# Token tiles as 32-wide blocks, and four wide products for the eight sample states

**Trace summary.** One profiled execution on the slowest core, in us unless ns is written; L12 is line 12 of the kernel. 1 busy time (PEld: TensorE's weight loads), 2 busy tenths in 40 slices (PEclk: granted clock), 3 DMA queues, 4 the chain that ended last, 5 costly groups with the idle time before them and its releaser, 6 DMA issues. The chain is left out here.

```text
span 1139.1 us, 22001 instructions
## 1 busy us (share of the span) xinstructions
PE 1125.9 (99%) x8411; PEld 1108.5 (97%) x8411; DVE 775.7 (68%) x1153; ACT 433.2 (38%) x877; POOL 550.3 (48%) x535
## 2 busy tenths in 40 slices
PE   8999999999999999999999999999999999999996
PEld 7889999999999999999999999999999999999996
DVE  4356556556465675789777776777877777877856
ACT  6322422313224442643333333335552443544414
POOL 0144233253150431044242322322999899999992
PEclk9999999999999999999999999999999999999999
DMA  6432331331411232254435344437962544464314
GB/s 206 136 104 84 95 109 55 107 102 48 121 58 58 59 121 82 75 177 149 150 124 179 118 149 149 135 136 262 330 195 76 172 150 136 144 187 149 94 39 149
DMA packets 162521, 147.21 MB, mean 129 GB/s; under 512 B 8029, under 2 KB 124997, under 8 KB 162431
## 3 DMA queue, kind: packets, MB, share of 16 engines
q1 hardware_dynamic: 157335, 142.79, 39.2%
q10 hardware_dynamic: 5096, 3.20, 0.9%
HBM read 101.77 MB, written 44.20 MB: 128 GB/s over the span
## 5 line engine op out<-in xcount | busy, mean ns | idle before, releaser
L1977 PE MATMUL pair<-m_hi,dn_hi 128*128 128x258 f32 (+2 forms) x896 | 255.6, 285 | 0.7 <-DVE a L1737 0.3
L1977 PE MATMUL pair<-b_hi,up_hi 128*128 128x258 f32 x896 | 253.7, 283 | 0.0
L1978 PE MATMUL pair<-b_lo,up_hi 128*128 128x258 f32 x896 | 253.6, 283 | 0.0
L1978 PE MATMUL pair<-m_lo,dn_hi 128*128 128x258 f32 (+2 forms) x896 | 253.5, 283 | 0.0
L1979 PE MATMUL pair<-m_hi,dn_lo 128*128 128x258 f32 (+2 forms) x896 | 253.3, 283 | 0.0
L1979 PE MATMUL pair<-b_hi,up_lo 128*128 128x258 f32 x896 | 252.3, 282 | 0.0
L1769 PE MATMUL pair<-x_hi,w_both 128*128 128x344 f32 (+2 forms) x576 | 188.3, 327 | 0.1
L1771 PE MATMUL pair<-x_hi,w_both 128*128 128x344 f32 (+2 forms) x576 | 184.5, 320 | 0.0
L1770 PE MATMUL pair<-x_lo,w_both 128*128 128x344 f32 (+2 forms) x576 | 184.1, 320 | 0.0
L1737 DVE TENSOR_TENSOR hid<-pair,hid 128x516 f32<-128x516 f32 (+2 forms) x194 | 124.7, 643 | 77.1 <-PE pair L1979 75.0
L1977 PEld LDWEIGHTS pair<-m_hi,dn_hi 128*128 128x128 f32 x896 | 168.9, 188 | 2.3 <-issue 1.2
(11 more groups left out here) (214 smaller groups left out, 2065.9 us busy)
## 6 DMA issues: line engine op xcount, KB each, us to landing
m_raw<-m_dram SPq DMA_DIRECT2D x56, 516.0 KB, 4.9
m_dram<-hid SPq DMA_DIRECT2D x64, 258.0 KB, 3.7
up_raw<-w_up_dram SPq DMA_DIRECT2D x32, 512.0 KB, 4.9
dn_raw<-w_down_dram SPq DMA_DIRECT2D x128, 128.0 KB, 2.4
w_raw<-w_in_dram SPq DMA_DIRECT2D x27, 512.0 KB, 3.6
m_dram<-hid SPq DMA_DIRECT2D x16, 774.0 KB, 3.9
h_dram<-hid SPq DMA_DIRECT2D x8, 516.0 KB, 3.1
h_in<-h_dram SPq DMA_DIRECT2D x16, 258.0 KB, 6.1
```

The costliest lines, as they stand in the source:

```text
L1977: m_.matmul(to, shs[k], mhs[k], start=STARTS[i] and k == 0, stop=False, skip_group_check=more)
L1978: m_.matmul(to, shs[k], mls[k], start=False, stop=False, skip_group_check=more)
```

**Starting point.**

| | us |
|---|---|
| time, median of 3 | 1140.71 |
| the profiled execution's own time | 1140.91 |
| its span | 1139.1 |
| TensorE matmul busy | 1125.9 (99%) |
| VectorE busy | 775.7 (68%) |
| ScalarE busy | 433.2 (38%) |
| GpSimd busy | 550.3 (48%) |
| mean granted TensorE clock | 0.998 |

**Reference program.**

```python
z = rmsnorm(h, norm_mix) @ w_in                 # 1024 -> 3584, cut into u, c, b, q, k, v, g
y_conv = b_gate * causal_conv3(c_gate * u_in)   # depthwise, width 3
S = gamma * S_prev + k^T v                      # per head 128 x 128, one state per sample
o = q @ S                                       # 8 samples: 8 vectors, 8 states
y_ret = head_rmsnorm(o) * silu(g)
h = h + concat(y_conv, y_ret) @ w_out
h = h + square(relu(rmsnorm(h, norm_mlp) @ w_up)) @ w_down
```

**Patch.** Six of the nine token tiles (2 to 7) aren't turned by TensorE. Four DMAs for each fetch the tile from the input in runs of 32 floats, so that 32 by 32 blocks lie where they belong, and one VectorE transpose of 32 by 32 blocks finishes it into `hid`. ScalarE then copies the high part from there and VectorE subtracts. The rows are still loaded as before too, for the sum of squares.

In a head, the eight states are copied to a rounded high part (ScalarE) and a low part (VectorE), and the queries are written as 8 high and 8 low columns. In the middle of column tile 13 four products of 512 columns move all states past the 16 query columns; before VectorE reads column tile 14 it picks the diagonal blocks in eight dependent operations, and behind column tile 14 one small product adds the high and low rows and turns them. The steps that used the old result move two or three column tiles later.

```diff
+BLK = range(2, XT - 1)
...
+            def load_blocks(i):
+
+                if i >= BLK[2]:
+                    sp.wait_ge(turned, i - BLK[2] + 1)
+                rows = xp[P * i:P * i + P, :].rearrange("(j b) (k q a) -> q b k j a", b=SQ, q=4, a=SQ)
+                for q in range(4):
+                    sp.dma_start(x_blk[i % 2][SQ * q:SQ * q + SQ, :, :, :], rows[q]).then_inc((sq_moved, kB_moved)[i % 2], 16)
...
             load_x(1)
+            load_blocks(2)
+            load_blocks(3)
             load_x(2)
             for i in range(3, XT):
                 load_x(i)
+                if i + 1 in BLK:
+                    load_blocks(i + 1)
...
+                if i in BLK:
+                    act.wait_ge(turned, i - BLK[0] + 1)
+                    s.activation(x_hi[:, :, c0:c1], hid[:, :, c0:c1], ACT.Copy).then_inc(xhi_done, 2)
+                    return
...
+                            act.wait_ge(rot_added, 6 * h + 6)
+                            s.activation(s_hi[:, :, :], state[:, :, :], ACT.Copy).then_inc(state_dec, 1)
...
+                if i in BLK:
+                    dve.wait_ge(xhi_done, 2 * i + 2)
+                    d.tensor_tensor(x_lo[:, :, c0:c1], hid[:, :, c0:c1], x_hi[:, :, c0:c1], ALU.subtract).then_inc(xlo_done, 2)
+                    return
...
+            def x_turn(i):
+
+                c0, c1 = tok(i)
+                dve.wait_ge((sq_moved, kB_moved)[i % 2], 64 * ((i - BLK[0]) // 2 + 1))
+                d.transpose(hid[:, :, c0:c1].rearrange("p k (j b) -> p k j b", b=SQ), x_blk[i % 2][:, :, :, :]).then_inc(turned, 1)
...
-                        if j == 15:
+                        if j == 14:
+
+                            dve.wait_ge(smp_done, 3 * h + 1)
+                            for b in range(SAMPLES):
+                                part = QS_B[0:2 * SAMPLES, b // 4, P * (b % 4):P * (b % 4) + P]
+                                if b == 0:
+                                    mine(d.tensor_scalar(o_ext[0:2 * SAMPLES, :], part, fold[:, b:b + 1], None, ALU.mult))
+                                else:
+                                    ins = d.scalar_tensor_tensor(out=o_ext[0:2 * SAMPLES, :], in0=part, scalar=fold[:, b:b + 1], in1=o_ext[0:2 * SAMPLES, :], op0=ALU.mult, op1=ALU.add)
+                                    if b < SAMPLES - 1:
+                                        mine(ins)
+                            ins.then_inc(masked, 1)
+                        if j == 16:
...
+                        if j == 12:
+
+                            dve.wait_ge(rot_added, 6 * h + 6)
+                            qs = q_rot[:, PROMPT:COLS]
+                            mine(d.tensor_copy(q_ext[:, 0:SAMPLES], qs))
+                            d.tensor_tensor(q_ext[:, SAMPLES:2 * SAMPLES], qs, q_ext[:, 0:SAMPLES], ALU.subtract)
+                            dve.wait_ge(state_dec, 2 * h + 2)
+                            d.tensor_tensor(s_lo[:, :, :], state[:, :, :], s_hi[:, :, :], ALU.subtract).then_inc(state_new, 1)
...
-                if i + 2 < XT:
+                if i + 2 < XT and i + 2 not in BLK:
                     transposes(i + 2)
...
+                        if j == 13:
+                            def middle():
+                                pe.wait_ge(state_new, 2 * h + 2)
+                                for hb in range(2):
+                                    m_.matmul(QS_B[0:2 * SAMPLES, hb, :], q_ext[:, :], s_hi[:, 4 * hb:4 * hb + 4, :].rearrange("p b e -> p (b e)"),
+                                              start=True, stop=False, skip_group_check=True)
+                                    ins = m_.matmul(QS_B[0:SAMPLES, hb, :], q_ext[:, 0:SAMPLES], s_lo[:, 4 * hb:4 * hb + 4, :].rearrange("p b e -> p (b e)"),
+                                                    start=False, stop=True, skip_group_check=True)
+                                ins.then_inc(smp_done, 1)
...
-                        if j == 12:
-
-                            pe.wait_ge(state_new, h + 1)
-                            pe.wait_ge(rot_added, 6 * h + 6)
-                            for b in range(SAMPLES):
-                                ins = m_.matmul(SMP_B[:, b:b + 1], state[:, b, :], q_rot[:, PROMPT + b:PROMPT + b + 1], start=True, stop=True)
-                            ins.then_inc(smp_done, 1)
...
+                        if j == 14:
+
+                            pe.wait_ge(masked, 9 * h + 9)
+                            m_.matmul(SMP_B[:, 0:SAMPLES], o_ext[0:2 * SAMPLES, :], fold, start=True, stop=True).then_inc(smp_done, 1)
```

More of the change, by code:

```diff
@@ L176 @@
 ENDS = ((0, META, 0), (PROMPT, COLS, META))
+BLK = range(2, XT - 1)
+TURN0 = len(BLK)
+MOVED0 = 64 * len(BLK) // 2
 def program(nc, io):
@@ L242, in program @@
         c_rows = at("c_rows", [CH], F32, r1)
+        x_blk = [at(f"x_blk{i}", [KT, 4, SQ], F32, t + 3 * W4 + XT * P * 4 + 4096 * i) for i in range(2)]
         k_tok = at("k_tok", [CHUNKS, P], F32, w + 3 * 4096)
@@ L254, in program @@
         prm = at("prm", [PROWS], F32, region(4 * PROWS))
-        small = at("small", [104], F32, region(416))
+        small_at = region(416)
+        small = at("small", [104], F32, small_at)
         eps = small[:, 0:1]
@@ L259, in program @@
         k_smp = small[:, 58:66]
+        fold = small[0:2 * SAMPLES, 88:88 + SAMPLES]
+        q_ext = at("q_ext", [2 * SAMPLES], F32R, small_at + 4 * 72)
+        s_hi = at("s_hi", [SAMPLES, P], F32R, r1)
+        o_ext = at("o_ext", [P], F32, r1 + 4096)
+        s_lo = at("s_lo", [SAMPLES, P], F32R, t + 3 * W4 + XT * P * 4 + 4096)
         ssq_f, std_f, rstd_f = small[:, 96:98], small[:, 100:102], small[:, 102:104]
@@ L352, in program @@
         O_B, SC_B, KT_B, S_B, SMP_B = bank[3:8]
+        QS_B = pair[2]
         XT_B = [(bank[3], bank[4]), (bank[5], bank[6])]
@@ L458, in _ @@
         def _(sp):
+            def load_blocks(i):
[4 more added lines that the diff above has]
+                    sp.dma_start(x_blk[i % 2][SQ * q:SQ * q + SQ, :, :, :], rows[q]).then_inc((sq_moved, kB_moved)[i % 2], 16)
             def load_x(i):
                 if i >= 3:
-                    sp.wait_ge(xlo_done, 2 * (i - 2))
+                    if i - 3 < BLK[0]:
+                        sp.wait_ge(xlo_done, 2 * (i - 2))
                     sp.wait_ge(ssqx_done, i - 2)
@@ L501, in turn_first @@
             def turn_first(h):
-                sp.wait_ge(turned, 3 * h + 1)
+                sp.wait_ge(turned, TURN0 + 3 * h + 1)
                 sp.dma_start(kA_dram, kA_sq[:, :]).then_inc(sq_moved, 16)
             def turn_rest(h):
-                sp.wait_ge(sq_moved, 176 * h + 16)
+                sp.wait_ge(sq_moved, MOVED0 + 176 * h + 16)
                 sp.dma_start(k_meta[0:META, :].rearrange("r (b s) -> r b s", s=SQ),
@@ L512, in turn_rest @@
                     sp.dma_start(kA_sq[SQ * j:SQ * j + SQ, SQ:SQ + CH].rearrange("r (b x) -> r b x", b=4), kA_dram[:, SQ + P * j:SQ + P * j + P].rearrange("(b r) x -> r b x", b=4)).then_inc(sq_moved, 16)
-                sp.wait_ge(turned, 3 * h + 2)
+                sp.wait_ge(turned, TURN0 + 3 * h + 2)
                 sp.dma_start(kB_dram, kB_sq[:, :]).then_inc(kB_moved, 16)
-                sp.wait_ge(kB_moved, 80 * h + 16)
+                sp.wait_ge(kB_moved, MOVED0 + 80 * h + 16)
                 for j in range(4):
@@ L519, in turn_o @@
             def turn_o(h):
-                sp.wait_ge(turned, 3 * h + 3)
+                sp.wait_ge(turned, TURN0 + 3 * h + 3)
                 sp.dma_start(o_dram, u_n[:, 0:CHUNKS * P]).then_inc(sq_moved, 16)
-                sp.wait_ge(sq_moved, 176 * h + 112)
+                sp.wait_ge(sq_moved, MOVED0 + 176 * h + 112)
                 for j in range(4):
@@ L884, in x_high @@
                 c0, c1 = tok(i)
+                if i in BLK:
+                    act.wait_ge(turned, i - BLK[0] + 1)
+                    s.activation(x_hi[:, :, c0:c1], hid[:, :, c0:c1], ACT.Copy).then_inc(xhi_done, 2)
+                    return
                 for hf in halves:
-                    act.wait_ge(xT_done, 2 * i + hf + 1)
+                    act.wait_ge(xT_done, 2 * min(i, BLK[0]) + hf + 1)
                     src = XT_B[i % 2][hf][:, :].rearrange("p (k c) -> p k c", c=P)[:, :, 0:rows_of(i)]
@@ L950, in retention @@
                     if step < 0:
-                        wait_alone(act, sq_moved, 176 * h + 96)
+                        wait_alone(act, sq_moved, MOVED0 + 176 * h + 96)
                         s.activation(k_meta[0:META, :], k_meta[0:META, :], ACT.Copy,
@@ L954, in retention @@
                     else:
-                        wait_alone(act, kB_moved, 80 * h + 80)
+                        wait_alone(act, kB_moved, MOVED0 + 80 * h + 80)
                     s.activation(k_tok[:, c0:c0 + 4, :].rearrange("p c (b s) -> p b c s", s=SQ), src.rearrange("p (b c s) -> p b c s", b=4, s=SQ), ACT.Copy,
@@ L989, in head @@
                         if j == 11:
-                            act.wait_ge(state_new, h + 1)
```

(48 more changed lines are left out.)

**Predicted.** The prediction took TensorE to bound the kernel in both changed stages. From 1140.7 us, -4.3 in the V stage and +14 in the heads gave about 1150 us; it predicted 1149 us, range 1137 to 1157.

**Effect.** The kernel now needs 1.2% more time.

The changed kernel took 1154.76 us (median of 4 runs, 1152.83 to 1155.06) beside 1140.2 us for the kernel before in the same comparison: ratio 1.0119, 95% interval 1.0107 to 1.0132, slower by about 14.6 us.

A forecast was written before the change was run, and what follows sets the result against it.

The forecast's parts named there:

- The token tiles in blocks: V stage: six tiles lose their TensorE transposes, 5.3 us; late blocks give back 1 us, so -4.3 us.
- The products: Heads: eight sample products of 1.70 us become four wide and a small one, about 1.2 us; 0.5 us less per head.
- The place of the wait: Heads: products wait about 1 to 2 us in tile 13; the wait is 4.5 us, net 4.0 us per head.
- the term for the query columns: Heads, before the products in tile 13: VectorE gets 0.4 us for the queries.
- the large subtraction: Heads, VectorE before the products in tile 13: 1.2 to 3 us for the low states.
- VectorE's lateness: Heads: VectorE has no gap from 201.6 to 209.2 us and reads tile 13 more than 2 us late.
- The picking itself: Heads, after tile 13's read: eight dependent VectorE operations on 128 columns, 0.34 us each with a gap, 3.0 us in all.
- The sum in the heads: All heads: net 4.0 us lost per head, less in the last, which has no transpose; about +14 us.
- The way to the other side: Heads, tiles 12 to 14: VectorE has more slack, waits under 0.5 us a head; about 1134 us; faster overall 0.17.

The follow-up runs named there:

- the spread-out kernel: The change with query columns and low state parts made before VectorE's last convolution step, and picking one tile later in heads 0 to 2: 1137.80 us, ratio 0.9976.

**Why the prediction was right, and where its steps were off.**

The forecast was a slower kernel, 1149 us in a range of 1137 to 1157; the kernel took 1154.76 us against 1140.2 before. The direction and the kind of cause were right: TensorE has to wait for VectorE in the heads. The loss forecast for the heads was too small, 14 us in place of 18.9, and what it left out is the clock.

The main cause: TensorE stands still in the middle of column tile 13 of each head until VectorE has written the low parts of the eight states, 14.3 us over the four heads by the waits of its weight loads (its products stand idle for 3.8 us in three heads and 1.7 us in the last), and then runs at half clock for a while, which costs 5.4 us. VectorE is that late because GpSimd's instructions beside them hold two tiny steps in front of the low parts, for 3.5 us in head 1 (below, the hold). In the last head only the first of them was held (1.75 us, the second took 0.17), and the wait was 1.7 us in place of 3.8; with GpSimd held back until the low parts were written, no product waited more than 0.3 us there. With the picking and the low parts only moved in time, and no arithmetic taken away, the kernel took 1137.80 us beside 1140.98 for the kernel before, and the heads lasted 315.33 us instead of 332.35.

- The token tiles in blocks. Predicted: 5.3 us of TensorE transposes gone, 1 us given back. Measured with the token blocks alone: 1135.52 us against 1140.98, a gain of 5.5 us, although the DMA engines were 94% busy from 20 to 52 us in place of 55%. In the five kernels with blocks the heads begin 4.4 to 5.7 us earlier, so between nothing and 0.9 us was given back. The saving shows because TensorE was the engine without a gap there.
- The products. Predicted: 1.70 us of eight fp32 products against about 1.2 us of the new ones, 0.5 us saved in each head. In the spread-out kernel the heads are 1.9 us longer than before and hold 4.2 us of waits that the kernel before has not: 2.3 us less work, 0.6 a head. With the waits of the change filled by unused products, the same reckoning gives 2.4. So the new products cost less than the old.
- The place of the wait. Predicted: 1 to 2 us in tile 13, and the rest, up to 4.5 us in all, behind tile 14. Measured: 3.8 us in tile 13 and 0.4 us in all behind tile 14. The step that failed is the term for the query columns, "0.4 us": two steps on 8 columns took 2.04 and 1.81 us, since GpSimd's instructions of 2.41 and 1.90 us ran beside them. With GpSimd held back until the low parts were written they took 0.16 and 0.17 us. The prediction had seen that a large subtraction could take 3 us there, without naming GpSimd as the reason, and allowed that for the large subtraction alone; it took 1.21. The three together were put at 1.6 to 3.4 us and took 5.0.
- VectorE's lateness. The prediction took as the reason that VectorE is without a gap and 2 us late between tiles 12 and 14. That is what the profile before shows, but about 3.3 us of that stretch were themselves the hold: two steps of 3.07 and 2.68 us that take 1.21 and 1.23 us with GpSimd idle. With GpSimd held back until the low parts were written, the wait in tile 13 fell from 14.3 to 2.2 us, but the hold moved to a step in front of the picking (3.20 us in place of 1.23), 8.9 us of wait appeared behind tile 14, and the kernel took 1147.59 us. Moving the hold to another step that TensorE waits for gives back 6 of 19 us; with the steps placed so that it falls elsewhere 17 of 19 came back. The picking itself was priced right: 0.33 and 2.58 us, put at 3.0.
- The clock. The prediction had no term for it. In the trace of the change TensorE's granted clock falls to 0.50 (1.2 GHz) in or just behind each idle stretch of 3.8 us, and three stretches of 3.4, 5.7 and 3.1 us of work run there with a product every 0.287 us instead of 0.157. With the waits of tile 13 filled by unused products the clock stayed at 1.00, the state products started when they had, and the kernel took 1149.16 us: 5.4 us less in the heads.
- The sum in the heads, predicted as +14 us: 14.3 (waits for the low parts) + 1.5 (two smaller waits, 1.1 and 0.4) + 5.4 (clock) - 2.3 (less work) = 18.9 us, which is what the two traces differ by (332.35 - 313.41). The 5.4 and the 2.3 come from the experiments. Without the clock it is 13.5 us, close to the 14 predicted, and that is luck in part: the prediction's waits (4.5 us a head, less in the last) nearly equal the 15.8 us measured, but it had most of them behind tile 14 and for the picking, while nearly all stood in tile 13.

The way to the other side that was named, moved subtractions at 1.2 us and hardly any wait, came half true: they do run at 1.2 us, because two tiny steps in front of them take the hold instead. The waits were not under 0.5 us a head, as that way needed.

**What to carry to other kernels.**

Before work is moved to an engine with much idle time, look at the gap-free stretch where it will stand: VectorE was 68% busy here, but the new steps came where it was already more than 2 us late, and between two products of an engine that had no slack. Price a small step by what may block it, not by its columns: 8 columns took 2 us beside GpSimd, and 0.16 us without. Where two engines hold each other, moving one step moves the hold to the next; arrange that it falls on a step for which nobody waits. Each wait of 3.8 us on TensorE cost 1.4 to 2.6 us more by the clock (an estimate, 45% of low stretches of 3.1 to 5.7 us). So make an operand ahead of its use and ahead of what may hold its maker: in the kernel that gained, the low parts were ready 1.7 us before TensorE came to them. The same arithmetic, token blocks included, was worth 3.2 us of gain or 14.6 us of loss by its place alone.

**What the runs showed of the hardware.**

- The granted clock fell to 0.50 in all three heads with idle stretches of 3.8 us, and in three heads with 2.2 to 2.3 us (GpSimd held back), but not behind waits of 1.7, 1.0 and 0.7 us. When it fell and how much low work followed differed for the same wait of 3.8 us: in head 0 it fell 0.5 us behind the end of the idle time, and 3.4 us of low work followed; in head 1 it fell 1.1 us before the end, and 5.7 us followed.
- The hold hits whichever of the two comes second. In the kernel with GpSimd held back, GpSimd's gate product started at 201.62 us beside a VectorE subtraction that ended at 202.56, and took 3.20 us in place of 2.41; VectorE's scaling of `o_tok` then started beside it and took 3.20 us in place of 1.23.
- Loads in runs of 128 bytes kept up with TensorE. Between 16 and 50 us of the change's trace 22,059 packets moved 7.40 MB at 218 GB/s, 20,768 of them under 512 bytes, and a block transpose of VectorE of 1024 columns took 1.25 us; TensorE had no gap from 20 to 52 us. The Trainium skill, "DMA: Bandwidth & Descriptors", section "Specifications", gives 512 bytes or more as the size for full line rate; 218 GB/s over this stretch, against 419 in its best slice, doesn't contradict it, and the V stage could bear it.
